# Softmax denominators summed on 32 rows, RoPE without the swap matmul, and the norm's sums on VectorE

**Profiler page.** One profiled execution on the slowest core, in us unless ns is written; L12 is line 12 of the kernel. 1 busy time (PEld: TensorE's weight loads), 2 busy tenths in 40 slices (PEclk: granted clock), 3 DMA queues, 4 the chain that ended last, 5 costly groups with the idle time before them and its releaser, 6 DMA issues.

```text
span 1564.6 us, 23659 instructions; the slowest of 8 cores (1545.8 to 1564.6 us)
## 1 busy us (share of the span) xinstructions
PE 1460.5 (93%) x7425; PEld 713.1 (46%) x7556; DVE 620.1 (40%) x816; ACT 520.3 (33%) x851; POOL 419.9 (27%) x313
## 2 busy tenths in 40 slices
PE   0999899989999999999999999988999899899999
PEld 0344344434444444444444455545666544344444
DVE  2663243252270333333320488815666625112211
ACT  2352342331452444444431222245777600000000
POOL 2231210220220666666660233303343210100000
PEclk9999999999999999999999999998999999999999
DMA  9676756234734223223336423269775495975554
GB/s 205 199 218 212 135 173 192 67 135 148 143 115 105 60 63 74 62 68 75 75 87 156 108 85 91 58 204 261 225 196 198 158 253 93 173 190 160 151 154 142
DMA packets 148500, 221.66 MB, mean 142 GB/s; under 512 B 10720, under 2 KB 112736, under 8 KB 137568
## 3 DMA queue, kind: packets, MB, share of 16 engines
q1 hardware_dynamic: 126224, 177.68, 36.3%
q0 software_dynamic: 22160, 42.47, 17.2%
HBM read 203.86 MB, written 58.72 MB: 168 GB/s over the span
## 4 chain that ended last, share of the span: by engine, by line
PE 73%; DMA 9%; DVE 5%; ACT 5%; issue 3%; POOL 3%; SPq 1%; ACTq 0%; DVEq 0%; POOLq 0%
PE ps_pacc L815 37%; PE ps_py L988 12%; PE ps_pacc L811 8%; PE ps_po L972 5%; DMA sb_xr<-x_own 3%; DMA sb_xq<-x_t 3%; DVE sb_sqb L1097 2%; POOL sb_xacc L683 2%; PE ps_pnum L936 2%; ACT sb_sqb L1004 2%; PE ps_psc L899 2%; PE ps_pden L938 2%; PE ps_psc L895 2%; DMA VR<-sb_ot 1%; DVE sb_hTb L1108 1%
## 5 line engine op out<-in xcount | busy, mean ns | idle before, releaser
L815 PE MATMUL ps_pacc<-sb_hTa,sb_wbf 128*128 128x512 bf16 x2505 | 562.3, 380 | 3.0 <-issue 0.2
L815 PEld LDWEIGHTS ps_pacc<-sb_hTa,sb_wbf 128*128 128x128 bf16 x2560 | 251.0, 98 | 304.5 <-issue 5.8
L815 PE MATMUL ps_pacc<-sb_hTb,sb_wbf 128*128 128x512 bf16 x753 | 169.3, 381 | 0.8
L683 POOL TENSOR_TENSOR sb_xacc<-sb_xacc,sb_sqb 128x512 f32<-128x512 f32 x70 | 88.6, 1265 | 172.7 <-DVE sb_sqb L1097 172.6
L696 POOL TENSOR_TENSOR sb_ot<-sb_t 32x512 bf16<-32x512 f32 x80 | 100.5, 1256 | 113.1 <-DVE sb_t L1191 112.7
L988 PE MATMUL ps_py<-sb_wo,sb_mixA 128*128 128x512 bf16 x503 | 120.7, 380 | 10.3 <-DVE sb_yo L1248 8.2
L1078 ACT ACTIVATE sb_PT<-ps_psc 128x512 bf16<-128x512 f32 x192 | 110.6, 596 | 46.9 <-PE ps_psc L899 46.9
L811 PE MATMUL ps_pacc<-sb_wbf,sb_hTa 128*128 128x512 bf16 x512 | 116.7, 391 | 6.8 <-DVE sb_hTa L1108 6.8
L988 PE MATMUL ps_py<-sb_wo,sb_mixF 128*128 128x512 bf16 x501 | 121.0, 382 | 0.5
L1248 DVE TENSOR_TENSOR sb_yo<-ps_py,sb_xr 128x512 f32<-128x512 f32 x64 | 44.3, 692 | 188.5 <-PE ps_py L988 123.0
L815 PEld LDWEIGHTS ps_pacc<-sb_hTb,sb_wbf 128*128 128x128 bf16 x768 | 75.6, 98 | 92.9 <-issue 3.4
(11 more groups left out here) (88 smaller groups left out, 1597.0 us busy)
## 6 DMA issues: line engine op xcount, KB each, us to landing
sb_xq<-x_t SPq DMA_DIRECT2D x40, 1024.0 KB, 11.0
sb_wbf<-w_in POOLq DMA_DIRECT2D x32, 1024.0 KB, 10.2
sb_xr<-x_own SPq DMA_DIRECT2D x64, 256.0 KB, 3.5
y<-sb_yo SPq DMA_DIRECT2D x64, 256.0 KB, 2.5
VR<-sb_ot SPq DMA_DIRECT2D x64, 128.0 KB, 4.4
KS<-sb_ot SPq DMA_DIRECT2D x64, 128.0 KB, 2.0
US<-sb_ug SPq DMA_DIRECT2D x64, 128.0 KB, 1.9
sb_kT<-KS SPq DMA_DIRECT2D x8, 1024.0 KB, 6.4
```

The source lines that it names most:

```text
L683: h.tensor_tensor(out=xacc[block % 2][:], in0=xacc[block % 2][:], in1=sqb[m % 2][:, 0, :], op=ALU.add).then_inc(s_xa, 1)
L815: m = h.matmul(pacc[a][:], lhsT=wbf[:, sl, c, 128 * it.sub:128 * it.sub + 128], rhs=src[:, c, :], start=c == 0, stop=c == 15)
```

**Old kernel.**

- time, median of 3 runs: 1574.01 us
- profiled execution: 1566.48 us, span of its slowest core 1564.6 us
- spans of all cores in it: 1545.8 to 1564.6 us
- granted TensorE clock of the cores: 0.989 to 0.994 of full speed
- PE (TensorE) busy: 1460.5 us, 93% of the span
- PEld (weight loads, beside PE): 713.1 us, 46%
- DVE (VectorE) busy: 620.1 us, 40%
- ACT (ScalarE) busy: 520.3 us, 33%
- POOL (GpSimd) busy: 419.9 us, 27%
- share of the chain that ended last: PE 73%, DMA 9%, DVE 5%, ACT 5%, POOL 3%, issue 3%

**Task.**

```python
def _rmsnorm(x, gain):
    return x * rsqrt(mean(x * x, axis=-1) + 1e-6) * gain
def _partial_rope(x):                      # HEAD_DIM 128, ROPE_DIM 32, half = 16
    x1, x2, rest = x[..., :16], x[..., 16:32], x[..., 32:]
    return concatenate([x1 * cos - x2 * sin, x1 * sin + x2 * cos, rest], axis=-1)
def _layer(x, ...):                        # 2048 wide, 8 attention heads of 128
    proj = einsum('bsd,de->bse', _rmsnorm(x, rms_gain), w_in)     # 2048 -> 6144
    q, k, v, g_a, u_f, g_f = split(proj)
    q, k = _partial_rope(_rmsnorm(q, q_gain)), _partial_rope(_rmsnorm(k, k_gain))
    # patterns (window, dilation): (128, 1), (512, 4), (2048, 16); the three outputs are
    # merged by softmax denominators: sum of the numerators over sum of the denominators
    attn = _dilated_attention(q, k, v) * silu(g_a)
    four = _fourier_mix(u_f, w_fourier) * silu(g_f)
    return x + einsum('bse,ed->bsd', concatenate([attn, four]), w_out)
```

**Patch.** The four sets of queries are position mod 4. A block's 512 columns are summed by four matmuls of 128 columns with 32 columns of `ones`, each to its own 32 rows of one bank per head, four blocks in a row. The reciprocal is taken once a head on 128x512, goes to DRAM as 4x512 and comes back broadcast to 128 rows (`recB`); `accN` is kept in residue order, and the gating on GpSimd reads it so. The division moves from steps 6 to 9 of the next head to steps 20 to 23. The weights' feature order is changed on the host so that the rotary halves lie in rows 0 to 15 and 32 to 47; the swap matmul goes, and VectorE reads the other half's rows from SBUF (64 rows, sin 0 where there is nothing to rotate). GpSimd's part of the x norm's sums moves to VectorE as two adds in place. The first four items run quarter by quarter of the norm, the first x loads after block 0 come two items later and after the second weight unit, and the loads of the next head stand ahead of the broadcast. GpSimd's wait for all projection stores stands after its first `q16` copy.

```diff
 NO = 5
-NP = 6
+NP = 9
 NPS = 4
...
-X_FROM = {1: 0, 2: 8, 3: 16, 4: 34, 5: 46, 6: 66, 7: 74, 8: 96, 9: 104}
+X_FROM = {1: 2, 2: 8, 3: 16, 4: 34, 5: 46, 6: 66, 7: 74, 8: 96, 9: 104}
...
+def residues(t, block, j):
+
+    if block["d"] == 1:
+        return t[:].rearrange("p (m j r) -> p j r m", j=4, r=4)[:, j]
+    return t[:, 128 * j:128 * j + 128]
+
+
+def residue_sums(t, block, j):
+
+    rows = t[32 * j:32 * j + 32, :]
+    if block["d"] == 1:
+        g = block["group"]
+        return rows.rearrange("p (r m) -> p r m", r=4)[:, :, 32 * g:32 * g + 32]
+    return rows[:, 128 * block["r"]:128 * block["r"] + 128]
+
+
...
+        def sp_spread_rec(h, hd):
+
+            h.wait_ge(s_reD, hd + 1)
+            h.dma_start(out=RS[hd], in_=rec[0:128:32, :]).then_inc(d_rec, 16)
+            h.wait_ge(d_rec, 16 * (hd + 1))
+            if hd >= 2:
+                h.wait_ge(s_nD, 4 * (hd - 1))
+            h.dma_start(out=recB[hd % 2][:], in_=RS[hd].rearrange("j c -> (j c)").partition_broadcast(128)
+                        ).then_inc(d_recB, 16)
+
         def v_rows(pair, first, n):
...
-            h.wait_ge(d_w[0], 16)
+            h.wait_ge(d_w[1], 16)
             sp_load_x(h, 1, 0)
...
                     h.dma_start(out=gaT[:], in_=GAS[hd]).then_inc(d_ga, 16)
 
 
+            sp_spread_rec(h, 7)
...
-        def pool_x_sum(h, m):
-
-
-            block, k = m // 8, m % 8
-            if k == 0:
-                return
-            h.wait_ge(s_xh, m + 1)
-            if k >= 2:
-                h.wait_ge(s_xa, 7 * block + k - 1)
-            h.tensor_tensor(out=xacc[block % 2][:], in0=xacc[block % 2][:], in1=sqb[m % 2][:, 0, :],
-                            op=ALU.add).then_inc(s_xa, 1)
...
             h.wait_ge(s_evD, it.freed[1])
             h.wait_ge(d_rope, 32)
-            h.tensor_tensor(out=t1[p][:], in0=ot[it.ot][0:32, :], in1=cosT[:, tsl], op=ALU.mult).then_inc(s_t1, 1)
+            h.tensor_tensor(out=t1[p][:], in0=ot[it.ot][0:64, :], in1=cosT[:, tsl], op=ALU.mult).then_inc(s_t1, 1)
             h.wait_ge(s_t1, it.q + 1)
             h.wait_ge(s_t2, it.q + 1)
-            h.tensor_tensor(out=ot[it.ot][0:32, :], in0=t1[p][:], in1=t2[p][:], op=ALU.add).then_inc(s_rot, 1)
+            h.tensor_tensor(out=ot[it.ot][0:64, :], in0=t1[p][:], in1=t2[p][:], op=ALU.add).then_inc(s_rot, 1)
 
...
+                if hd == 1:
+                    h.wait_ge(s_acc, len(ITEMS))
+                    h.wait_ge(s_evD, N_EV["dve"])
+                    h.wait_ge(s_evA, N_EV["act"])
+                    for o in range(NO):
+                        h.wait_ge(d_ot[o], 16 * OT_STORES[o])
+                    for k in range(NG):
+                        h.wait_ge(d_ug[k], 16 * 64 // NG)
                 if hd < 8:
                     h.wait_ge(d_hq[hd % 2], 16 * (hd // 2 + 1))
                     if hd >= 1:
@@ -760,8 +777,9 @@
                 if hd >= 1:
                     h.wait_ge(s_nD, 4 * hd)
                     h.wait_ge(d_ga, 16 * hd)
-                    h.tensor_tensor(out=mixA[:, hd - 1, :], in0=accN[(hd - 1) % 2][:], in1=gaT[:],
-                                    op=ALU.mult).then_inc(s_mixA, 1)
+                    h.tensor_tensor(out=mixA[:, hd - 1, :].rearrange("p (m r) -> p m r", r=16),
+                                    in0=accN[(hd - 1) % 2][:].rearrange("p (r m) -> p m r", r=16),
+                                    in1=gaT[:].rearrange("p (m r) -> p m r", r=16), op=ALU.mult).then_inc(s_mixA, 1)
...
         def pe_x_sum(h, block):
 
-            h.wait_ge(s_xa, 7 * block + 7)
+            h.wait_ge(s_xh, 8 * block + 8)
...
+        def pe_first_items(h):
+
+
+            h.wait_ge(d_w[0], 16)
+            h.wait_ge(d_w[1], 16)
+            for quarter in range(4):
+                h.wait_ge(s_h, quarter + 1)
+                for it in ITEMS[:NA]:
+                    for c in range(4 * quarter, 4 * quarter + 4):
+                        m = h.matmul(pacc[it.n][:].rearrange("p (u e) -> p u e", u=2),
+                                     lhsT=tokens(it)[:, c, 128 * it.tile:128 * it.tile + 128], rhs=wbf[:, 0:2, c, :],
+                                     start=c == 0, stop=c == 15)
+                        if c == 15:
+                            m.then_inc(s_acc, 1)
+
         def pe_maps(h):
...
         def pe_proj(h):
             pe_x_sum(h, 0)
-            for n in range(len(ITEMS) + 2):
+            pe_first_items(h)
+            for n in range(NA, len(ITEMS) + 2):
...
-                if n >= 2 and ITEMS[n - 2].qk:
-                    it = ITEMS[n - 2]
-                    q = it.q
-                    h.wait_ge(s_evD, it.freed[1])
-                    if q >= 2:
-                        h.wait_ge(s_t2, q - 1)
-                    h.matmul(ppq[q % 2][:], lhsT=pswap[:], rhs=ot[it.ot][:], start=True, stop=True).then_inc(s_ppq, 1)
 
...
             if hd % 2 == 0:
                 sl, pairs = hd // 2 % 2, hd // 4 + 1
@@ -933,12 +958,25 @@
             if block["first"]:
                 pe_wait_group(h, hd, block["group"])
             for k, p in enumerate(block["pieces"]):
-                h.matmul(columns(num, p), lhsT=v_tile(hd, p["v"]), rhs=columns(PT[n % NP], p),
-                         start=block["first"] and k == 0, stop=block["last"] and k == len(block["pieces"]) - 1)
-            h.matmul(den[:], lhsT=ones[:], rhs=PT[n % NP][:], start=block["first"], stop=block["last"]).then_inc(s_pv, 1)
+                last = block["last"] and k == len(block["pieces"]) - 1
+                m = h.matmul(columns(num, p), lhsT=v_tile(hd, p["v"]), rhs=columns(PT[n % NP], p),
+                             start=block["first"] and k == 0, stop=last)
+                if last:
+                    m.then_inc(s_num, 1)
+
+        def pe_sums(h, hd, b):
+
+            n = N_BLOCKS * hd + b
+            block = BLOCKS[b]
+            if b == 0 and hd >= 2:
+                h.wait_ge(s_lnD, hd - 1)
+            for j in range(4):
+                m = h.matmul(residue_sums(pden[hd % 2], block, j), lhsT=ones[:, 0:32], rhs=residues(PT[n % NP], block, j),
+                             start=b == 0, stop=b == N_BLOCKS - 1)
+            m.then_inc(s_pv, 1)
 
...
                 if n < 8 * N_BLOCKS:
                     pe_scores(h, n // N_BLOCKS, n % N_BLOCKS)
                 if n >= 3:
-                    pe_values(h, (n - 3) // N_BLOCKS, (n - 3) % N_BLOCKS)
+                    hd, b = (n - 3) // N_BLOCKS, (n - 3) % N_BLOCKS
+                    pe_values(h, hd, b)
+                    if b % SUM_BLOCKS == SUM_BLOCKS - 1:
+                        for k in range(SUM_BLOCKS):
+                            pe_sums(h, hd, b - SUM_BLOCKS + 1 + k)
 
...
             if m >= 2:
-                block, k = (m - 2) // 8, (m - 2) % 8
-                if k == 0:
-                    h.wait_ge(s_xh, m - 1)
-                else:
-                    h.wait_ge(s_xa, 7 * block + k)
+                h.wait_ge(s_xh, m - 1)
             h.activation(out=sqb[m % 2][:], in_=xq[n % NXQ][:, 2 * (m % 2):2 * (m % 2) + 2, :],
...
                     if n >= NP:
                         h.wait_ge(s_pv, n - NP + 1)
                     h.activation(out=PT[n % NP][:], in_=psc[n % NPS][:], func=AF.Exp, scale=ATT_SCALE).then_inc(s_pt, 1)
-                if n >= N_BLOCKS + 5 and (n - 5) % N_BLOCKS < 4:
-
-                    hd, part = (n - 5) // N_BLOCKS - 1, (n - 5) % N_BLOCKS
-                    cols = slice(512 * part, 512 * part + 512)
-                    h.wait_ge(s_aD, N_GROUPS * (hd + 1))
-                    h.activation(out=accD[hd % 2][:, cols], in_=accD[hd % 2][:, cols], func=AF.Ln).then_inc(s_lnD, 1)
-                    h.wait_ge(s_lnD, 4 * hd + part + 1)
-                    h.activation(out=accD[hd % 2][:, cols], in_=accD[hd % 2][:, cols], func=AF.Exp,
-                                 scale=-1.0).then_inc(s_reD, 1)
+                if n >= N_BLOCKS and n % N_BLOCKS == 5:
+
+                    hd = n // N_BLOCKS - 1
+                    h.wait_ge(s_pv, N_BLOCKS * (hd + 1))
+                    if hd >= 1:
+                        h.wait_ge(d_rec, 16 * hd)
+                    h.activation(out=rec[:], in_=pden[hd % 2][:], func=AF.Ln).then_inc(s_lnD, 1)
+                    h.wait_ge(s_lnD, hd + 1)
+                    h.activation(out=rec[:], in_=rec[:], func=AF.Exp, scale=-1.0).then_inc(s_reD, 1)
 
...
             block, k = m // 8, m % 8
+            acc, sq2 = xacc[block % 2], sqb[m % 2]
             h.wait_ge(s_xs, m + 1)
-            if k == 0 and block >= 2:
-                h.wait_ge(s_sum, block - 1)
-            out = xacc[block % 2][:] if k == 0 else sqb[m % 2][:, 0, :]
-            h.tensor_tensor(out=out, in0=sqb[m % 2][:, 0, :], in1=sqb[m % 2][:, 1, :], op=ALU.add).then_inc(s_xh, 1)
+            if k == 0:
+                if block >= 2:
+                    h.wait_ge(s_sum, block - 1)
+                h.tensor_tensor(out=acc[:], in0=sq2[:, 0, :], in1=sq2[:, 1, :], op=ALU.add).then_inc(s_xh, 1)
```

(107 more changed lines are left out.)

16 lines of the change are left out of this document (4 added, 12 removed).

**Outcome.** Change in run time: +0.29%.

The changed kernel took 1579.28 us (median of 20 runs) beside 1575.2 us for the kernel before (20 runs); the ratio is 1.0029, with a 95% interval of 1.0015 to 1.0042. The prediction was 1528 us (1506 to 1552). Disturbed executions of both kernels are left out of the ratios. The profiled execution of before (1566.5 us) lies 9 us under that median and the one of after (1578.7 us) at its own, so the spans differ by more than the kernels do.

The account below looks back on a forecast made before the run. TensorE, busy for 93% of the span, was taken to bound the kernel. With parallel sums, 17 + 13 + 1 + 13 + 7 - 2 = 49 us off 1574, part of it doubted, gave 1528 us (1506 to 1552, 8 times in 10).

Parts of the forecast that it names:

- a head lasts about 21.5 us: Attention: with parallel sums a head shrinks from 22.95 to about 21.5 us; with serial sums about 23.5 us.
- The 13 us for shorter heads: Attention: parallel sums shorten the heads by some 13 us in all; serial sums lose 3 us.
- the 7 us for the first q16 copy: Start of attention: the first q16 copy, at 1057.18 us behind stores, comes early and saves another 7 us.
- a way to a slower kernel: Attention: serial small sums with width-change penalties, much slower gating, heads of 28 us, about 1582 us; slower by over 0.3%: 0.04.
- the 32-row sums: Attention, rival raised for the experiments: the 32-row sums lower TensorE's clock by themselves; no chance given.
- What the sums give: Attention: four 32-row sets running at once free up to 0.16 us a block, 31 us in all; little reaches the end.
- The swap matmuls: Projection: the 80 swap matmuls go, each holding the chain 0.21 to 0.22 us, 17 us off the path.
- The norm: x norm: TensorE's 18.1 us wait for GpSimd's running sum over nine blocks should mostly go, counted as 13 us.
- the start: Kernel start: gains about 1 us; later loads of x block 1 take back what the quarters give.
- The end of attention: End of attention: the last head's trip through DRAM costs 2 us.

**Why the prediction was wrong.**

**Main cause.** The change divides a head's numerators at steps 20 to 23 of the next head, since the reciprocals travel through DRAM. So GpSimd's gating (5.24 us) starts only after a head's last scores. Behind it stand the copy of the next head's queries (3.85 us), which block 8 of the 24 needs, and VectorE's copies of the next numerators into the accumulator. In six heads TensorE waits for the two one after the other, 16.3 and 6.7 us in all, and its clock then falls to half. The late division alone, put into the kernel before with no other edit, costs 1.73% (27 us): more than the whole change (0.29%), whose other parts give part of it back.

**The step that failed: "a head lasts about 21.5 us".** Of attention the prediction said that a head would shrink from 22.95 to 21.5 us. That was built as 9.5 us from the last scores to block 8 plus 16 blocks at 0.75 us. A head in the trace of 25.9 us, from its first scores at 1120.4 us to the next head's at 1146.3 us, shows both halves: the gating started 1.3 us in (1.4 us had been said), block 8 at 10.6 us, and the other 16 blocks took 15.3 us instead of 12.0 us. The chain on GpSimd was foreseen; mis-sized were the gating, 5.24 us with its reads in residue order against the 4.12 us of before (1.1 us a head), and the price of the gap. The prediction counted a gap as its own length. In this head TensorE waited 0.73 and 2.72 us within 3.8 us; the granted clock fell to 0.50 during the second wait and stayed there for 6.8 us, 5.5 us of them with TensorE at work, which costs 2.8 us more. By the medians over the cores attention lost 17.1 us to the lower clock, 2.7 us before the change and 10.0 us with the late division alone. What makes it 7 us more than with the late division alone wasn't tried. Attention was forecast 20 us shorter, the earlier first q16 copy included, and came out 18 us longer.

Two more terms of these 20 us were off. The 13 us for shorter heads is more than eight heads at 22.95 - 21.5 us give (11.6 us). And the 7 us for the first q16 copy hardly came: its wait of 6.8 us went, but in its place TensorE waited 5.65 us for V values (1053.1 to 1058.8 us).

The prediction had a way to a slower kernel that ends at 1582 us, near what was measured, but that is luck. It wanted sums that run one after another and heads of 28 us. Only its slower gating came true (5.24 us) and, at 0.1 us, the penalty at a change of width.

The page "TensorE: Matmul & The Clock Gate" of the Trainium skill says, in its Part 1, that idling throttles TensorE's clock from 2.4 to 1.2 GHz and that activity releases it. The trace agrees: 0.50 in the stretches from 1130 to 1136 us, behind a stretch with 0.28 us of work in 2 us.

**It isn't the 32-row sums.** With the trip issued earlier and the division at steps 16 to 19 the kernel was 0.8% faster than before (ratio 0.9921), and its heads without a gap took 20.8 to 21.2 us at a clock of 0.99 to 1.00, against 22.9 to 23.0 us before. The page "TensorEngine Tiling (Array Packing)" of the Trainium skill says under Key Properties that tiles work in parallel and that a change of tiling mode drains the engine. The changed kernel's trace agrees with the first: 16 sums took 0.34 us. On the second it shows, on the chain, 0.32 us instead of 0.22 us for the first wide matmul behind a batch:

```profile
1113.19 0.34 PE ps_pden L974 x16
1113.53 0.32 PE ps_psc L921
1113.85 0.24 PE ps_psc L925 x4
```

**What the sums give was over-sized.** Up to 31 us were counted as freed by a fourfold rate. Per head two of the six batches have dilation 1 and take 1.03 us, more than four wide sums (4 x 0.22 us); four take 0.34 us, and each switch adds 0.1 us: by this estimate about 4.0 us instead of 24 x 0.22 = 5.3 us, or 10 us in all. TensorE's work in this stage, taken at full clock, shrank by 13 us.

**The swap matmuls: right.** 17 us were forecast, and the stretch of q and k items shrank from 359.8 to 342.3 us. The rotation on VectorE got slower (1.12 and 1.23 us for the two halves, against 0.67 us for one product before) and nobody waited for it longer.

**The norm: over-sized.** 13 us were forecast from moving the running sum off GpSimd and 1 us from the start (first items run by quarters of the norm, the next x loads later). TensorE's waits for that sum went from 18.1 us in nine blocks to 18.8 us in three. The short ones went; two of some 5 us stayed (5.44 and 6.25 us before, 5.29 and 4.50 us after); and block 1's grew from 0.69 to 9.06 us. The later x loads are not the cause: with the start alone put back that wait was 10.09 us, and with the sums on GpSimd too 1.33 us. With the sums on VectorE TensorE is done with block 0 some 10 us earlier (its sum comes at 22.8 instead of 33.2 us), while block 1's sum comes no earlier (70.8 us, and 65.8 us before), since ScalarE's squares for it wait for x to land from DRAM. On a chip where the kernel before took 1563.6 us, the changed kernel with the start alone put back took 1564.3 us (ratio 1.0007), and with the sums on GpSimd too 1568.0 us (ratio 1.0036): the sums gave about 4 us. That the start took about 3 us follows only from comparing ratios whose intervals overlap (1.0007 and 1.0029). The 14 us by which the profile of the changed kernel is longer between the first sum and the first head norm are mostly its stretches at a granted clock of 0.81 (9 us), which no other profile shows; why they are there is open.

**The end of attention: under-sized.** 2 us were counted for the last head's trip. TensorE never waited for it: its division was done at 1272.5 us, under DFT matmuls that ran to 1348.6 us. But the DFT stage grew by 8 us (by 5 to 7 us in the experiments on the changed kernel), and the wait is another one, on the changed kernel's trace:

```profile
PE ps_po L1014 <- DMA sb_urO<-US: 8.4, 1, 8.4
```

The second half of `urO` is loaded only after head 6's division, so it too moved from step 9 to step 23 of the last head, and was issued at 1251.3 us, 1.5 us before the DFT began. The kernel before with the late division alone shows the same, with 6.2 us of wait.

Not settled: how much of the trip's time is the DRAM itself and how much the loads in the same DMA engines. The 4 us more between the maps and attention weren't tried either; in the experiments on the changed kernel they were 1 to 3 us.

**What to carry to other kernels.**

Before an operation is put off by some steps, list all that hangs on its semaphore: here the gating, the query copy behind it in the same engine's order, the accumulator's reuse and a DFT load. A gap of TensorE of 3 to 5 us in a stretch that was gapless is to be priced at its length plus what the work behind it takes longer at half clock (here 3.4 + 2.8 us). Before two profiles are compared stage by stage, look at the granted clock in both: here 9 us of one row came from stretches at 0.81 in one execution. Work taken off TensorE pays only if the next head's inputs come as much earlier, and a round trip through DRAM in that path should be measured under the loads that run beside it.

**What the runs showed of the hardware that was not expected.**

- Sixteen matmuls of 128 columns, spread over four sets of 32 PSUM rows, took 0.34 us together, but 1.03 us when the moving columns were bf16 read 32 bytes apart and the output went in four pieces of 32 columns, at the same granted clock of 1.00. Which of the two costs it was not tried.
- A product whose bf16 input and output both go in steps of 32 bytes took VectorE 2.3 us for 512 columns, and the same shape in f32 and in order 0.69 us. GpSimd took 5.24 us for a product of 2048 columns with its f32 reads 512 bytes apart and 4.12 us with them in order.
- An 8 KB write to DRAM was reported done 7.6 us after its issue when the next head's key and query loads had been issued just before it (1080.39 to 1087.97 us in the changed kernel). In the run with the earlier trip, ahead of those loads, it took 2.4 us and 1.8 us in two heads, 4.6 us where a load of 512 KB had just been issued, and 6.1 us behind V loads.
- Eight cores at once showed stretches of 3 to 15 us at a granted clock of 0.81 with TensorE busy, 45 to 91 us a core, in one profiled execution out of eight; in the others the granted clock was 0.50 or 1.00 throughout.
